# FoX's query and key tiles by products of 512 columns, added up by ScalarE and VectorE

**Profile.** The page is one execution under the profiler, slowest core; times in us unless marked ns, Lnnn a source line. Parts: engine busy times, 40 slices in busy tenths (PEclk is TensorE's granted clock), DMA queues, the critical chain, the costliest instruction groups (busy, mean ns, idle before and its releaser), DMA issues.

```text
span 1699.0 us, 24292 instructions
## 1 busy us (share of the span) xinstructions
PE 1653.6 (97%) x9712; PEld 1435.6 (84%) x9712; DVE 1188.2 (70%) x1965; ACT 877.2 (52%) x1521; POOL 71.5 (4%) x109
## 2 busy tenths in 40 slices
PE   7999999899999999999999999999999999999997
PEld 6888899778888888889888888888888998888886
DVE  5666657966666676676877666786667786666676
ACT  5544446564444454445755444555444665454444
POOL 0000000311000000001210000000000000100000
PEclk9999999899999999999999999999999999999999
DMA  8545256024555465546445555555554344455541
GB/s 362 187 186 190 110 199 248 1 100 174 186 186 189 170 223 186 186 152 232 150 174 199 193 195 182 203 180 188 186 187 179 149 143 141 182 215 187 186 161 50
DMA packets 32112, 301.56 MB, mean 177 GB/s; under 512 B 3824, under 2 KB 4352, under 8 KB 6016
## 3 DMA queue, kind: packets, MB, share of 16 engines
q1 hardware_dynamic: 32000, 300.01, 47.8%
HBM read 298.93 MB, written 1.06 MB: 177 GB/s over the span
## 4 chain that ended last, share of the span: by engine, by line
PE 90%; DVE 5%; ACT 2%; issue 1%; POOL 1%; DMA 0%; SPq 0%; DVEq 0%
PE bank L470 31%; PE bank L460 26%; PE bank L459 12%; PE bank L449 8%; PE bank L462 2%; DVE w_lo L422 1%; PE bank L500 1%; PE bank L2072 1%; PE bank L2074 1%; PE bank L1669 1%; PE bank L1157 1%; ACT w_hi L415 1%; POOL rstd L979 1%; PE bank L597 0%; PE bank L1142 0%
## 5 line engine op out<-in xcount | busy, mean ns | idle before, releaser
L422 DVE TENSOR_TENSOR w_lo<-w_raw,w_hi 128x1024 fp32r<-128x1024 f32 (+6 forms) x541 | 588.0, 1136 | 201.1 <-ACT w_hi L415 200.6
L460 PE MATMUL bank<-xT,w_hi 128*128 128x512 f32 x1920 | 673.9, 396 | 0.6 <-DVE w_lo L422 0.6
L415 ACT ACTIVATE w_hi<-w_raw 128x1024 fp32r<-128x1024 f32 (+5 forms) x551 | 506.4, 979 | 120.1 <-PE bank L470 97.7
L459 PE MATMUL bank<-xT,w_lo 128*128 128x256 f32 x1680 | 468.5, 279 | 0.0
L460 PEld LDWEIGHTS bank<-xT,w_hi 128*128 128x128 f32 x1920 | 351.6, 188 | 70.4 <-DVE w_lo L422 1.0
L459 PEld LDWEIGHTS bank<-xT,w_lo 128*128 128x128 f32 x1680 | 316.7, 189 | 10.4
L784 ACT ACTIVATE ff_silu<-ff_silu 128x256 f32<-128x256 f32 x123 | 51.5, 419 | 389.2 <-DVE ff_silu L934 389.2
L470 PE MATMUL bank<-w_hi,hT_hi 128*128 128x512 f32 x488 | 190.6, 391 | 0.5 <-DVE hT_lo L943 0.5
L470 PE MATMUL bank<-w_lo,hT_hi 128*128 128x512 f32 x488 | 189.9, 389 | 0.0
L470 PE MATMUL bank<-w_hi,hT_lo 128*128 128x512 f32 x488 | 189.9, 389 | 0.0
L934 DVE TENSOR_REDUCE ff_silu<-bank 128x256 f32<-128x512 f32 x123 | 84.9, 690 | 105.2 <-PE bank L460 104.1
(11 more groups left out here) (392 smaller groups left out, 2183.3 us busy)
## 6 DMA issues: line engine op xcount, KB each, us to landing
w_raw<-in_ffn_a SPq DMA_DIRECT2D x22, 1536.0 KB, 6.6
w_raw<-in_ffn_b SPq DMA_DIRECT2D x22, 1536.0 KB, 6.6
w_raw<-in_ffn_c SPq DMA_DIRECT2D x22, 1536.0 KB, 6.5
w_raw<-in_ffn_d SPq DMA_DIRECT2D x22, 1536.0 KB, 6.6
w_raw<-in_ffn_e SPq DMA_DIRECT2D x22, 1536.0 KB, 6.6
w_raw<-in_ffn_f SPq DMA_DIRECT2D x22, 1536.0 KB, 6.5
gains<-in_gains SPq DMA_DIRECT2D x11, 1024.0 KB, 4.6
w_raw<-in_mla_up SPq DMA_DIRECT2D x8, 1280.0 KB, 5.6
```

What stands on the lines that cost most here:

```text
L415: nc.scalar.activation(hi, src, ACTF.Copy).then_inc(w_hi_made, 1)
L422: nc.vector.tensor_tensor(lo, src, hi.bitcast(F32), ALU.subtract).then_inc(w_lo_made, 1)
L459: nc.tensor.matmul(o[:, 0:SEQ], lo[:, c], xT[:, k, 0, :], start=False, stop=False)
L460: ins = nc.tensor.matmul(o, hi[:, c], xT[:, k, :, :], start=(k == 0), stop=(k == KD - 1))
```

**Starting point.**

- median of 3 runs: 1702.36 us
- the profiled execution's own time: 1700.29 us
- its span: 1699.0 us
- PE busy: 1653.6 us (97%)
- DVE busy: 1188.2 us (70%)
- ACT busy: 877.2 us (52%)
- 806 to 866 us, the loop over pairs: PE, DVE, ACT busy: 59.43, 47.99, 42.54 us of 60
- granted clock there: 1.00

**Task.**

```python
def fox_mixer(x, w_in, b_f, w_o):
    B, S, _ = x.shape                      # 1, 256; D_MODEL 1024, 16 heads of 64
    h = x @ w_in
    q = h[..., :D_MODEL].reshape(B, S, FOX_HEADS, FOX_HEAD_DIM)
    k = h[..., D_MODEL:2 * D_MODEL].reshape(B, S, FOX_HEADS, FOX_HEAD_DIM)
    v = h[..., 2 * D_MODEL:3 * D_MODEL].reshape(B, S, FOX_HEADS, FOX_HEAD_DIM)
    f_logit = h[..., 3 * D_MODEL:].astype(jnp.float32) + b_f.astype(jnp.float32)
    cum = jnp.cumsum(jax.nn.log_sigmoid(f_logit), axis=1).transpose(0, 2, 1)
    ...
        s = jnp.einsum('bqhd,bkhd->bhqk', qb, k).astype(jnp.float32) * scale
        return s + cb[:, :, :, None] - cum[:, :, None, :]
    o = causal_block_attention(scores, v)
    return o.reshape(B, S, D_MODEL) @ w_o
```

**Change tried.** The query and key tiles are made by `feature_major_twice`, in which the high weight meets high and low input in one product of 512 columns: columns 0 to 255 of the bank hold high by high and low by high, columns 256 to 511 hold high by low. ScalarE copies the first half as before, and VectorE multiplies the second half by the scale and adds the copy. The semaphore `fox_qk_made` that PE waits for is now raised by VectorE.

```diff
-                feature_major(psum[part][:, 0:SEQ], w_hi[...], w_lo[...], lambda k: (2 * k + part) * P,
-                              KD, xT_hi, xT_lo, range(KD)).then_inc(fox_tile, 1)
+                feature_major_twice(psum[part][:, :], w_hi[...], w_lo[...],
+                                    lambda k: (2 * k + part) * P).then_inc(fox_tile, 1)
...
+        fox_half_made = sem("fox_half_made")
+        fox_parts = ((fox_q, 64 ** -0.5), (fox_k, 1.0))
...
             def copy_projected(p, part):
...
-                nc.scalar.activation(dst[p % 2][:, :], psum[part][:, 0:SEQ], ACTF.Copy, scale=scale).then_inc(fox_qk_made, 1)
+                nc.scalar.activation(dst[p % 2][:, :], psum[part][:, 0:SEQ], ACTF.Copy, scale=scale).then_inc(fox_half_made, 1)
...
+            def add_half(p, part):
+                dst, scale = fox_parts[part]
+                dve.wait_ge(fox_half_made, 2 * p + part + 1)
+                nc.vector.scalar_tensor_tensor(dst[p % 2][:, :], psum[part][:, SEQ:2 * SEQ], scale, dst[p % 2][:, :],
+                                               ALU.mult, ALU.add).then_inc(fox_qk_made, 1)
+
+            add_half(0, 0)
+            add_half(0, 1)
             for p in range(N_PAIRS + 1):
                 if p < N_PAIRS:
                     for h in (2 * p, 2 * p + 1):
                         add_bias(h)
                         dve_max(fox_s[h % 3], fox_nm[h % 3], 1.0, h)
+                    if p + 1 < N_PAIRS:
+                        add_half(p + 1, 0)
                     dve_normalise(fox_s[2 * p % 3], fox_sums[2 * p % 3], 2 * p)
                 if p + 1 < N_PAIRS:
                     dve_split(first["fox_qk"] + p + 2, 0, 2)
...
                 if p + 1 < N_PAIRS:
+                    add_half(p + 1, 1)
                     dve_split(first["fox_qk"] + p + 2, 2, 4)
```

More of the change, by code:

```diff
@@ L1767, in project @@
                     pe.wait_ge(fox_qk_made, 2 * p - 1 + part)
-                feature_major(psum[part][:, 0:SEQ], w_hi[chunks[i].pair], w_lo[chunks[i].pair], lambda k: (2 * k + part) * P,
-                              KD, xT_hi, xT_lo, range(KD)).then_inc(fox_tile, 1)
+                feature_major_twice(psum[part][:, :], w_hi[chunks[i].pair], w_lo[chunks[i].pair],
+                                    lambda k: (2 * k + part) * P).then_inc(fox_tile, 1)
             def pair_scores(p):
@@ L1857, in copy_projected @@
             def copy_projected(p, part):
-                dst, scale = ((fox_q, 64 ** -0.5), (fox_k, 1.0))[part]
+                dst, scale = fox_parts[part]
                 act.wait_ge(fox_tile, 10 + 2 * p + part)
```

**Outcome.** Run time stayed within half a per cent, up by 0.28%.

The changed kernel takes 1707.47 us (1705.81 to 1708.73) where the kernel before takes 1702.36 us: 5.1 us more, a ratio of 1.0028 with a 95% interval of 1.0019 to 1.0037. The profiled execution took 1706.39 us, its span is 1705.1 us against 1699.0.

A forecast was written before the change was run, and what follows sets the result against it. The prediction took VectorE's order of work to bound the pair loop instead of PE: 1.0 us for each of seven pairs, 7 us, swallowing PE's saving, plus about 0.5 us for the first pair, gave 1709.8 us, range 1706.0 to 1713.5.

The forecast's parts named there:

- PE's gain of 1.8 us: Query and key products in the head-pair loop: 512-column form saves 0.014 us per k tile, 1.8 us over 128.
- The loop turns from PE's to VectorE's: Loop over head pairs: VectorE's added 2.2 us exceeds its 1.2 us slack, costing 1.0 us for each of seven pairs.
- VectorE's wait for ScalarE's copy of the query: Before the normalisation in each pair: the query add must wait for that copy, idling VectorE 1.3 us.
- two adds of 0.45 us: VectorE's query and key adds of 256 columns, estimated from a 384-column instruction: 0.9 us for both per pair.
- a slack of 1.2: VectorE's wait for scores: 11.4 us in eight, less 3.1 occurring once, over seven: 1.2 us per pair.
- the split now stands behind the key's add, and PE waits for it: Next weights' split in each pair: VectorE stays busy until the next bias and PE waits; no separate size given.
- The first pair's adds: Ahead of the first scores: the first pair's add costs about 0.5 us.
- the forecast's mechanism: In the pair loop, VectorE's fixed order makes the query add's 1.3 us wait delay the normalisation and later work.
- Nothing is given back behind the loop: After the loop over pairs: PE is the limit there too, so none of the loss can be recovered.

**Why the time was forecast rightly and its main reason was not.**

The forecast was 1709.8 us, 1706.0 to 1713.5, and slower; measured were 1707.47. The loss lies in the loop over pairs, which grew by 5.30 us, from 72.17 to 77.47. The direction and the range held, but the step that carried most of the sum failed. That the time fell into the range was luck in part: one cause was priced too high, another was not priced at all, and the two errors nearly made up for each other. A step below is the time from one pair's scores to the next pair's, 8.45 us before the change and 9.03 after it in the middle of the loop.

- **PE's gain of 1.8 us** was about right: a query tile with 512-column products is 0.12 us shorter and a key tile 0.08, 1.6 us over eight pairs.
- **"The loop turns from PE's to VectorE's"** failed. The forecast charged 1.3 us a pair for VectorE's wait for ScalarE's copy of the query, plus two adds of 0.45 us, minus a slack of 1.2, 1.0 us for each of seven steps. The wait is there (1.32 us) and the adds take 0.42 us each, but in a middle step of 9.06 us VectorE still had 0.23 us to spare, in its wait for the copy of the key. From these two an estimate of VectorE's own turn is 9.06 - 0.23 = 8.83 us, 0.4 more than a step before, and not 1.0. Three things made that less than forecast. The slack in most steps was 1.43 us; the mean of 1.2 was drawn down by the first and the last step. Instructions on VectorE follow each other a little before the last one's end, so an add of 0.42 us holds up the next instruction by only 0.34. And the first normalisation, now 1.3 us later, no longer ran into GpSimd's adds (0.55 us where it took 0.83). With the query add moved to a place where it waits for nothing, the kernel still took 1706.3 us with a step of 9.10; with no query add at all, 1708.2 us.
- **The main cause of the measured outcome** is the key add's place in a chain across the engines, a part that the forecast named in one sentence (the split now stands behind the key's add, and PE waits for it) but did not price. Before, the key tile went from ScalarE's copy straight to the scores, and the next weights' split was begun while PE was still making the key tile (839.33) and was done before the scores (840.61 against 841.09). Now the split (1.28 us) stands behind the key add, and the add can start only when PE and ScalarE are done with the key tile. PE waits 0.28 us for the add ahead of the scores and 0.37 us for the split ahead of the next query tile; by starts, these two places grew by 0.35 and 0.43 us, against which stand 0.20 us saved. That is 0.58 us a middle step. Putting one of the two 0.68 us instructions of that split ahead of the key add, with the query add moved out of its way, took PE's wait for the split off and brought 1706.3 us to 1703.5. Making the query tiles alone by the new way, with the key's copy and split as before, cost only 1.5 us.
- **The edges of the loop.** The first pair's adds were forecast at 0.5 us and cost 0.29 (from the last split ahead of the loop to the first scores, 4.92 us became 5.21). The first step lost 0.95 us; moving the query add gave 0.77 of it back, so there the forecast's mechanism did hold, where VectorE's slack was only 0.80 us before. The last step lost 0.82 us; there too PE waited 0.17 us for VectorE's normalised weights, and moving the query add gave 0.23 back. The tail behind the last scores lost 0.33, which went when half of the split stood ahead of the key add (9.11 us before, 9.44 after the change, 9.11 then). With five middle steps at 0.58 that is 0.29 + 0.95 + 2.91 + 0.82 + 0.33 = 5.30 us, the growth of the loop.
- **By runs**, the same 5.30 us come apart so: moving the query add gave back 0.84, putting half of the split ahead of the key add another 2.40, and 2.06 were left, in which PE's wait for the key add still stands in every step.
- **Nothing is given back behind the loop**: as forecast, 823.47 us before and 823.43 us after.

The Trainium skill, in Perfetto Trace Analysis, section Optimization Strategy, tells the reader to find the gaps on the engine in question and what ends each of them. The trace agrees: PE's two gaps of 0.28 and 0.37 us name the key add and the split, while VectorE's far larger gap of 1.32 us, on which the forecast was built, holds up nothing that PE waits for in a middle step.

What stays open: the 0.28 us for the key add was not taken away by itself in the form with both adds. Nor was the split moved with the query add left in its place; by the estimate of 8.83 us, VectorE's own turn would then keep about 0.4 of the 0.58 us a middle step.

**What to carry to other kernels.**

VectorE takes its work here in a fixed program order, so an added instruction delays all that stands behind it, and the price is set by what other engines want from there: in this kernel, taking away a wait of 1.32 us a pair gave back 0.84 us in all, and moving one ready instruction of 0.68 us a pair then gave back 2.40. So do not compare only one engine's added work with its idle time: follow the loop once round across the engines, and ask for each new wait what now starts only after it. Work that is ready early, such as the split of weights for later, belongs ahead of an instruction that must wait for a late result, not behind it.

**What the runs showed of the hardware.**

VectorE's normalisation of a tile by one scalar per partition slows down when it meets GpSimd. Two such instructions (128 and 256 columns) took 0.83 us in the kernel before, started at 827.94 while a GpSimd add ran from 827.69 to 828.42, and 0.55 us in the changed kernel, where the wait for the query's copy had moved them past it. The kernel before:

```profile
827.69 0.73 POOL L1944 TENSOR_TENSOR fox_bias<-const,fox_k_cum 128x256 f32<-128x256 f32 x1
...
827.94 0.83 DVE L1708 TENSOR_SCALAR fox_s<-fox_s,fox_sums 128x128 f32<-128x128 f32 x2
```

With the query add moved behind the first half of the split, they met it again, and took 0.83 us again:

```profile
849.30 0.15 DVE L1706 RECIPROCAL fox_sums<-fox_sums 128x2 f32<-128x2 f32 x1
849.49 0.83 DVE L1708 TENSOR_SCALAR fox_s<-fox_s,fox_sums 128x128 f32<-128x128 f32 x2
```

The Trainium skill, in SBUF — State Buffer, section Who interferes with whom, says that VectorE and GpSimd share a pair of ports, that a `tensor_scalar` in a two-port mode and a GpSimd instruction exclude each other, and that the later of the two waits for the other's end. The trace agrees in part: the first of the two instructions, 0.29 us long when nothing is in its way, took 0.57 here, from 827.94 to 828.51, and so ended just behind the GpSimd add (828.42). It grew by 0.28 us and not by the 0.48 from its start to the add's end, and that it ran in a two-port mode no run shows. These 0.28 us a pair, which VectorE got back when the query wait moved the instruction, are part of why its own turn grew less than forecast.
